# Causal mask of wide score units: TensorE matmul or VectorE add in PSUM

### What is the reference?

```python
q_pos = pos0 + s0 + jnp.arange(qb)
ls = jnp.einsum('bqgrd,bqgnd->bqgrn', qi, k_sel) * scale
ps = masked_softmax(ls, tok_pos <= q_pos[None, :, None, None, None])
o_sel = jnp.einsum('bqgrn,bqgnd->bqgrd', ps, v_sel)
...
lw = jnp.einsum('bqgrd,bkgd->bqgrk', qi, kw) * scale
pw = masked_softmax(lw, mw[None, :, None, None, :])     # mw: k_pos <= q_pos within the window
o_win = jnp.einsum('bqgrk,bkgd->bqgrd', pw, vw)
o = g_cmp * o_cmp + g_sel * o_sel + g_win * o_win
```

### What does the change do?

In the layer 1 prompt attention, for dense units with i = 2 and i = 3 (64 units in all), the matmul with the identity is dropped, the second key matmul closes the bank and signals, and VectorE adds the mask to the last 128 columns in PSUM ahead of its maximum. `link` makes the next VectorE instruction wait on a semaphore until the one it wraps has ended. `self.dmask` is a 128x128 float32 tile in SBUF.

```diff
+        def masked_by_dve(g, i):
+            return beside is None and dense(g) and i >= 2
...
-                        nc.tensor.matmul(bank[:, 0:span], query, KL[:, 0:span], start=False, stop=False, skip_group_check=True)
+                        last = nc.tensor.matmul(bank[:, 0:span], query, KL[:, 0:span], start=False, stop=masked_by_dve(g, i), skip_group_check=True)
...
-                        if dense(g):
+                        if dense(g) and not masked_by_dve(g, i):
                             last = nc.tensor.matmul(bank[:, i * P:w], ID, MASK, start=False, stop=True, skip_group_check=True)
-                        else:
+                        elif not dense(g):
                             last = nc.tensor.matmul(bank[:, 0:span], ID, G["mask"][:, i, :], start=False, stop=True, skip_group_check=True)
                         last.then_inc(sems["scores"], 1)
...
                         dve.wait_ge(sems["scores"], made[step] + 1)
+                        g, i = units[n]
+                        if masked_by_dve(g, i):
+                            corner = ps[:, made[step] % S_BANKS, i * P:(i + 1) * P]
+                            link(nc.vector.tensor_tensor(corner, corner, self.dmask, ALU.add))
                         nc.vector.tensor_reduce(NM[:, n:n + 1], ps[:, made[step] % S_BANKS, 0:width(*units[n])], AX.X, ALU.max,
                                                 negate=True).then_inc(sems["maxima"], 1)
```

### What did one profiled run look like?

The page is one execution under the profiler, slowest core; times in us unless marked ns, Lnnn a source line. Parts: engine busy times, 40 slices in busy tenths (PEclk is TensorE's granted clock), DMA queues, the critical chain, the costliest instruction groups (busy, mean ns, idle before and its releaser), DMA issues. The chain is left out here.

```text
span 2365.4 us, 47746 instructions
## 1 busy us (share of the span) xinstructions
PE 2058.9 (87%) x18117; PEld 1864.3 (79%) x18117; DVE 1359.7 (57%) x2556; ACT 787.1 (33%) x1407; POOL 268.6 (11%) x430
## 2 busy tenths in 40 slices
PE   5987798779999996997789978988987786999998
PEld 3963675559999996994589968988974486999998
DVE  5335432458887634327366658876753358888732
ACT  3110332125544102012266654554531215454300
POOL 0001444000000000000012222212223100000000
PEclk8996889889999997997899988999998998999999
DMA  9328889452333221216320014434358613333221
GB/s 374 94 99 325 289 315 379 167 205 73 107 102 91 93 74 48 79 56 250 131 70 1 2 36 123 122 97 137 108 175 319 221 63 89 94 104 106 94 80 63
DMA packets 238678, 322.56 MB, mean 136 GB/s; under 512 B 18424, under 2 KB 195013, under 8 KB 231148
## 3 DMA queue, kind: packets, MB, share of 16 engines
q1 hardware_dynamic: 215317, 239.18, 31.0%
q0 software_dynamic: 21248, 77.62, 9.4%
q10 hardware_dynamic: 1887, 2.73, 0.3%
HBM read 311.56 MB, written 16.42 MB: 139 GB/s over the span
## 5 line engine op out<-in xcount | busy, mean ns | idle before, releaser
L2618 PE MATMUL ps<-CHi,W1H 128*128 128x256 f32 x768 | 221.8, 289 | 37.3 <-DVE CLo L2721 37.3
L2619 PE MATMUL ps<-CLo,W1H 128*128 128x256 f32 x768 | 219.8, 286 | 0.0
L2620 PE MATMUL ps<-CHi,W1L 128*128 128x256 f32 x768 | 219.6, 286 | 0.0
L943 PE MATMUL ps<-XHup,WLup 128*128 128x272 f32 x640 | 185.1, 289 | 0.0
L943 PE MATMUL ps<-XHup,WHup 128*128 128x272 f32 x640 | 183.8, 287 | 1.3 <-DVE G L1092 1.3
L943 PE MATMUL ps<-XLup,WHup 128*128 128x272 f32 x640 | 184.5, 288 | 0.0
L2618 PEld LDWEIGHTS ps<-CHi,W1H 128*128 128x128 f32 x768 | 150.0, 195 | 39.5 <-DVE CLo L2721 28.9
L2140 DVE TENSOR_REDUCE NM<-ps 128x1 f32<-128x128 f32 (+1 forms) x224 | 89.6, 403 | 125.3 <-PE ps L2019 89.2
L484 PE MATMUL ps<-XHdn,WHdn 128*128 128x272 f32 x704 | 147.9, 292 | 12.8 <-remote 5.5
L2099 ACT ACTIVATE P<-ps,NM 128x128 f32<-128x128 f32 (+1 forms) x224 | 101.5, 459 | 161.4 <-DVE NM L2140 156.6
L2619 PEld LDWEIGHTS ps<-CLo,W1H 128*128 128x128 f32 x768 | 150.1, 195 | 0.0
(11 more groups left out here) (560 smaller groups left out, 5323.5 us busy)
## 6 DMA issues: line engine op xcount, KB each, us to landing
H<-in_w_up SPq DMA_DIRECT2D x72, 512.0 KB, 5.0
Wearly<-in_w_mod SPq DMA_DIRECT2D x24, 1024.0 KB, 13.6
RAWdn<-in_w_down SPq DMA_DIRECT2D x14, 1408.0 KB, 6.6
RINGf<-in_cache_fox_k SPq DMA_DIRECT2D x48, 256.0 KB, 5.9
RINGf<-in_cache_fox_v POOLq DMA_DIRECT2D x44, 256.0 KB, 6.2
RINGf<-in_cache_fox_v SPq DMA_DIRECT2D x44, 256.0 KB, 8.3
RAWin<-in_nsa_w_in SPq DMA_DIRECT2D x20, 512.0 KB, 3.6
RINGf<-in_cache_fox_k POOLq DMA_DIRECT2D x38, 256.0 KB, 5.9
```

The lines of the kernel that those rows point to most:

```text
L943: last = self.nc.tensor.matmul(self.ps[:, bank + b, 0:HALF], wt[:, w, k, :], x[:, k, :], start=start and k == 0 and n == 0, stop=k == 3 an ...
L2618: nc.tensor.matmul(out, WH[:, sig, k, w], hi, start=(k == 0 and m == 0), stop=False, skip_group_check=True)
L2619: nc.tensor.matmul(out, WH[:, sig, k, w], lo, start=False, stop=False, skip_group_check=True)
L2620: last = nc.tensor.matmul(out, WL[:, sig, k, w], hi, start=False, stop=(k == KU - 1), skip_group_check=True)
```

### How fast was the old version?

| what | us |
|---|---|
| median of 3 runs | 2363.45 (2356.68 to 2365.94) |
| the profiled execution: its time | 2367.18 |
| the profiled execution: its span | 2365.4 |
| TensorE matmuls busy | 2058.9 (87%) |
| TensorE weight loads busy | 1864.3 (79%) |
| VectorE busy | 1359.7 (57%) |
| ScalarE busy | 787.1 (33%) |

### What was predicted before the run?

It took TensorE to bound the stage. Dropped matmuls at minus 5.5 us and new waits for the exponential at plus 5 us meant no change that matters: 2364 us, 8 in 10 between 2355 and 2376 us.

### Did it help?

The edit cost 0.74% of the run time.

The kernel became slower: 2377.26 us (median of 11 runs, 2370.99 to 2384.30) against 2360.62 us before (11 runs, 2354.05 to 2365.94). The ratio is 1.0074, 95% interval 1.0058 to 1.0089: 16.6 us more.

What follows compares the result with a forecast made beforehand.

Steps and rivals of the forecast that it cites:

- TensorE bounds the stage: Layer 1 prompt attention: TensorE is busy 48.99 of 50 us, VectorE 28.51, so removing a matmul should shorten the stage.
- The 64 dropped matmuls give back 4 to 7 us: TensorE, wide units: each mask matmul removed saves 0.06 to 0.11 us, 4 to 7 us for 64 units.
- One add with its wait costs VectorE 0.42 us: VectorE, wide units: 0.28 us for the add plus 0.14 us linked wait, 27 us for 64 units.
- TensorE waits 0.58 us for the exponential once per head already: Before the transposes, after VectorE normalized the group before: TensorE already waits 0.58 us once per head.
- the new wait is 0.3 us once a head, 5 us in all: Widest unit's transposes: two adds delay the exponential 0.84 us, less 0.1, against 0.44 us slack; 5 us over 16 heads.
- other places have more slack: Outside the widest unit's exponential and transposes, slack is said to exceed 0.44 us; no new wait is counted there.
- The way to the slower side that it named: Both dense groups of each head: new wait 0.6 us, 32 times, 19 us, less 5 saved: 2377 us; slower by over 0.5%, 0.17.

### Why was the prediction wrong?

It gave 2364 us, 2355 to 2376, most likely no change that matters; measured are 2377.26 us against 2360.62 us, 0.74% slower. Point by point:

- TensorE bounds the stage. Right in the main: it is busy for 48.99 us of 50 before, and 1.13 us more of waits in two heads made these 1.14 us longer. But work taken from it did not come back in full, as the next step shows.
- The 64 dropped matmuls give back 4 to 7 us. Too much: with the drop alone, the mask left out in those units, two heads took 25.60 us, not 25.87, which is 2.2 us for 16 heads; the kernel took 2357.49 us, 0.9995 of before (0.9981 to 1.0009). One mask matmul, of which two heads have eight, was worth 0.27 / 8 = 0.03 us. TensorE comes to the transposes earlier, and its weight loads then wait for the exponential for 12.7 us, not 7.0.
- One add with its wait costs VectorE 0.42 us. Right: the add takes 0.294 us and the maximum starts 0.43 us after it.
- TensorE waits 0.58 us for the exponential once per head already. Half right: the weight loads waited there 0.57 us in one head of two, and 0.35 us in the other, for the 384-column unit.
- **The step that failed: the new wait is 0.3 us once a head, 5 us in all, "other places have more slack".** The wait of the widest unit, which the prediction followed, was sized well: 0.26 us in each head. But for VectorE it took the average, 36 us of 50, and it passed over the 384-column unit, which has its own add. In one head of two that add stands right behind the normalization of the group before, where VectorE's rows leave no gap but the linked waits, and TensorE waited 0.77 us for this unit's exponential, where it had waited 0.21 us. In sum two heads have 1.13 us more of waits and are 1.14 us longer, an estimated 9.0 us for 16 heads, with the gain of the dropped matmuls already in it. With the add alone, all matmuls kept, two heads at full clock took 27.27 us, not 25.87: 1.40 us, or 11.2 us for 16 heads where the prediction had 5.
- The clock was not in the sum at all. In the profiled executions TensorE ran at 1.2 GHz for 27.3 us of the stage behind 1191 us, not 6.9. By the matmuls that such stretches held, half of the 20.4 us more is lost, an estimated 10.2 us; 11.3 us of the stage's 20.3 us are not explained by the full-clock waits. The page "TensorE: Matmul & The Clock Gate" of the Trainium skill, section "Terms", gives the penalty as about the throttled time times one minus the clock's share, by estimate 10.2 us here. The trace agrees: the 11.3 us left over lie within 1.1 us of it.
- The way to the slower side that it named, the wait in both dense groups of each head, 2377 us, has the measured time but not the reason: four heads at full clock take 2.26 us more, which is 9.0 us for all 16, and the rest of the stage's loss went with the clock.

**The main cause:** VectorE's added 0.43 us for each wide unit stands in the chain from scores to maximum to exponential to transpose, in the very stretch in which VectorE is already full. The add alone, with nothing taken from TensorE, brought the kernel to 2379.71 us against 2360.27; the drop alone took nothing measurable off. With the change TensorE's weight loads waited 22.2 us for the exponential, not 7.0, and its profile has 20.4 us more at half clock. It is the fullness of VectorE's queue as much as the one chain: with the transposes a step later and the copies left, the waits for the exponential vanished and the change was still 13.3 us slower than the kernel before with the same steps (2369.82 against 2356.49 us). Its value matmuls' loads now waited 12.2 us for VectorE's copies, not 1.3; how much of the 13.3 us these waits make is not settled.

What stays open: why the clock falls in one execution and not in another. The half-clock time in the stage was 6.9 us before, none with the drop alone, 20.5 us with the add alone and 27.3 us with the change, in one profile each. It is not in step with the loads' waits for the exponential, which were 7.0, 12.7, 18.6 and 22.2 us in that order. Nor does it need the adds: the kernel before with its transposes, copies and value matmuls one step later had 27.3 us at half clock too, and took 2370.91 us. Nor is it settled how much of the median's 16.6 us is the clock. By subtraction of the 9.0 us of full-clock waits it would be 7.6 us. The mean clocks of whole executions point the same way: the change had 0.914 to 0.923 in 11 executions, the kernel before 0.918 to 0.927 in 15. At an equal mean clock of 0.923, with four executions of each, the change took 2370.99 to 2378.13 us and the kernel before 2356.76 to 2365.52 us. So the clock alone does not make the loss: about 11 us remain between the medians of these four.

### What carries over to other kernels?

Before moving work from the bounding engine to one with spare average time, read the timeline of the stretch where the work will land: an engine at 57% may have no gap in just that group, and everything behind the new work in its queue is then late. Price the move by the latency it adds to the chain back to the bounding engine (here at most 0.43 us with the linked wait, of which 1.40 / 8 = 0.18 us per add came through), follow it for each unit that gets new work, and expect less back than the distance of starts: that was 0.06 us here, and 0.03 us came back. The section "Optimization Strategies" of the Trainium skill's page "Perfetto Trace Analysis" says to optimize those engines that block the critical path while the matmul engine idles waiting for them; here the change did the reverse, loading the engine that TensorE waited for, and the 16.6 us lost agree with the advice.

More slack by moving a pipeline stage helps only if no resource that the stage needs, here the bank freed by a copy, hangs on the same late work. With transposes, copies and value matmuls all one step later the change took 2381.17 us, no gain; with the transposes alone a step later 2369.82 us.

### What did the runs show of the hardware that was not expected?

- A 128-column mask matmul whose duration is 0.22 us was worth 0.03 us of the stage, part of the time it freed having gone into waits for the exponential.
- The granted clock fell to half where TensorE was never idle for long at a time: in the kernel after the longest idle time of its matmuls from 1291 to 1331 us is 0.85 us, and the clock stood at half at 1301 to 1308 us and again at 1318 to 1328 us. Nor does the busy time of the 10 us ahead tell in these traces when it falls. The stretch ahead of the fall in the kernel before:

```profile
1280.00:1290.00 10.00, 9.34 (x78) 8.75 (x77) 8.12 (x23) 6.98 (x16) 4.00 (x4) 1.00 0.00 0
```

With the drop alone the same place shows less work, 8.69 us, and then 8.82 and 8.67 us, and the clock stayed full:

```profile
1280.00:1290.00 10.00, 8.69 (x70) 7.70 (x68) 8.24 (x22) 7.73 (x18) 4.00 (x4) 1.00 0.01 2
```
